# Dropping the meta tokens from the last feed-forward stage, and a new order of work around the two feed-forward starts

### What is the reference?

```python
def swiglu(h, wg, wu, wd):
    return (jax.nn.silu(h @ wg) * (h @ wu)) @ wd
...
    for i in range(DEPTH):
        ...
        if i % N_MIXERS == 0:
            mix, cc = conformer_conv(hn, ...)
        else:
            mix, sc, ss = ssd_mixer(hn, ...)
        h = h + mix
        h = h + swiglu(rmsnorm(h, norm_ffn[i]), ffn_w_gate[i], ffn_w_up[i], ffn_w_down[i])
    return rmsnorm(h, norm_final), ...
...
    hp = jnp.concatenate([meta, x_prompt], axis=1)
    yp, cc_p, sc_p, ss_p = trunk(hp, cc0, sc0, ss0, N_META, *weights)
    y_prompt = yp[:, N_META:]
```

### What was edited?

1. Meta tokens in feed-forward 1. While adding the output projection into third 0, VectorE writes sample tokens 0 to 15 to the columns of the meta tokens (64 to 79). From there on, third 0 of layer 1 is 352 columns (16 to 367): all `dense` products of `pair` and `first_up`, the 4 `plain` blocks of each `fast`, `down`, and the elementwise work on third 0. The sample rows are stored by two transfers.
2. Start of a feed-forward. The fast loop of PE begins after 4 instead of 6 up tiles have been multiplied; `last_sum` and `last_low` move behind all of `first_up`, and the weight differences move out of `fast`, ahead of them. In layer 1, `first_sums(0)` moves before the third gate.
3. End of the state space stage. `out_last(0)` moves behind the chunk loop, the roots of the group norm are taken later in the last chunk, the group norm of the last third comes 4 tiles earlier. VectorE makes low parts only of third 0 between its additions; those of third 1 come after the additions, those of third 2 behind the first fold of the norm. ScalarE squares whole thirds rather than tiles, after tiles 12, 21 and 23.

```diff
+        def part(layer, c):
+
+            skip = META if layer == 1 and c == 0 else 0
+            return slice(c * TC + skip, (c + 1) * TC), slice(0, TC - skip), slice(skip, TC)
...
-            def dense(b, slot, offs, hi, lo, c, ks=None):
-
-                cs = slice(c * TC, (c + 1) * TC)
+            def dense(b, slot, offs, hi, lo, c, ks=None, layer=0):
+
+                cs, bs, _ = part(layer, c)
...
-                            mm = pe.matmul(bank[b][:, 0:TC], w[:, slot, w0:w0 + P], x[:, k, cs],
+                            mm = pe.matmul(bank[b][:, bs], w[:, slot, w0:w0 + P], x[:, k, cs],
...
                     def plain(b, i, ks, start):
-                        block(b, r + i, xhi[:, ks, c0s], xlo[:, ks, c0s], start, not start)
+                        block(b, r + i, xhi[:, ks, c0s], xlo[:, ks, c0s], start, not start, b0s)
...
-                                mm = pe.matmul(bank[q % 6][:, 0:TC], w[:, m * P:(m + 1) * P], x[:, k, c * TC:(c + 1) * TC],
+                                mm = pe.matmul(bank[q % 6][:, bs], w[:, m * P:(m + 1) * P], x[:, k, cs],
...
                 first_up()
-                pe.wait_ge(f_act, g0 + 6)
+                pe.wait_ge(f_act, g0 + 4)
...
-                    if last and c == NCH:
-                        vsum_last(1)
-                        out_last(0)
+                    if last and c == NCH:
+                        vsum_last(1)
                     s3(c)
                 if last:
-                    out_last(1)
-                    out_last(2)
+                    for q in range(3):
+                        out_last(q)
...
                 for q in range(24):
                     c, k, cs = edge_tile(q)
...
-                    sq = act.activation(work_f[c][:, k, :], h[:, k, cs], ACT.Square)
-                    if k == 7:
-                        sq.then_inc(h_sq, 1)
-                    if q == 20:
+                    if q == 19:
                         split(u, 0, done - 4)
+                    for third, at in enumerate((12, 21, 23)):
+                        if q == at:
+                            act.activation(work_f[third], chunk(h, third), ACT.Square).then_inc(h_sq, 1)
...
-                         ((7, lambda: vnorm_b(NG - 1, 2)), (10, lambda: vnorm_c(NG - 1, 2))))
+                         ((3, lambda: vnorm_b(NG - 1, 2)), (8, lambda: vnorm_c(NG - 1, 2))))
...
                 def first_up():
                     for q, (j, c) in enumerate(FIRST_UP):
...
-                        if q < 4:
+                        if layer < q + 1 < 5:
                             first_sums(q)
-                        else:
-                            last_sum(2 * q - 8)
-                            last_sum(2 * q - 7)
-                            last_low(2 * q - 8)
-                            last_low(2 * q - 7)
                         low(0, q, j, c)
+                    differences(0, False)
+                    for k in (0, 2):
+                        last_sum(k)
+                        last_sum(k + 1)
+                        last_low(k)
+                        last_low(k + 1)
...
                     dve.wait_ge(acc_done, A_FFN1 - 24 + q + 1)
-                    dve.tensor_tensor(h[:, k, cs], h[:, k, cs], bank[edge_bank(q)][:, 0:TC], ALU.add).then_inc(res_added, 1)
+                    b = bank[edge_bank(q)]
+                    if c == 0:
+                        dve.tensor_tensor(h[:, k, NS:NS + META], h[:, k, 0:META], b[:, 0:META], ALU.add)
+                        dve.tensor_tensor(h[:, k, META:NS], h[:, k, META:NS], b[:, META:NS], ALU.add)
+                        cs = slice(NS + META, TC)
+                    dve.tensor_tensor(h[:, k, cs], h[:, k, cs], b[:, cs.start - c * TC:TC], ALU.add).then_inc(res_added, 1)
                     if q == 2:
                         vnorm_lo(NG - 1, 1)
-                    if q:
+                    if 0 < q <= KT:
                         edge_low(q - 1, 24, C_FFN + KT)
...
-                    if q == 12:
+                    if q == 8:
                         vnorm_lo(NG - 1, 2)
-                edge_low(23, 24, C_FFN + KT)
+                for q in range(KT, 2 * KT):
+                    edge_low(q, 24, C_FFN + KT)
```

More of the change, by code:

```diff
@@ L645, in _ @@
                 sp.wait_ge(o_row, 2 * t + 2)
[L646 to L647 removed]
+                if t < 8:
+                    sp.dma_start(yp[t * P:(t + 1) * P, :], orow[0:n, t, :]).then_inc(stored, 16)
+                else:
+                    sp.dma_start(ys[META:NS, :], orow[0:NS - META, t, :]).then_inc(stored, 16)
+                    sp.dma_start(ys[0:META, :], orow[NS - META:NS, t, :]).then_inc(stored, 16)
+            sp.wait_ge(stored, 16 * (1 + 1 + DB + 10))
             sp.wait_ge(ct_out, 16 * 8 * NG)
@@ L766, in pair @@
                             pe.wait_ge(res_added, RA_SSD + 24 * (NG - 1) + q + 1)
[L767 to L770, removed]
+                        dense(3 * v + c, v, FULL, xhi, xlo, c, layer=int(n == N_FFN1))
+                        if n == N_FFN1 and c and not v:
+                            norm_sums(n, [c - 1])
+                    if n == N_FFN1 and c == 2:
+                        norm_sums(n, [2])
+                    elif n == N_FFN0 and c:
                         norm_sums(n, [0] if c == 1 else [1, 2])
@@ L896, in first_up, with block @@
                         pe.wait_ge(f_out, o0 + 2 * c + j + 1)
-                        dense(3 * j + c, j, FULL, xhi, xlo, c)
+                        dense(3 * j + c, j, FULL, xhi, xlo, c, layer=layer)
                         if q == 0 and layer == 0:
                             turn_history()
-                def block(b, i, hi, lo, start, stop):
+                c0s, b0s, _ = part(layer, 0)
+                def block(b, i, hi, lo, start, stop, bs=slice(0, TC)):
                     w_h, w_l = ring(i)
@@ L905, in block @@
                         for w, x in ((w_h, hi), (w_h, lo), (w_l, hi)):
-                            mm = pe.matmul(bank[b][:, 0:TC], w[:, k * P:(k + 1) * P], x[:, k], start=start and k == 0 and x is hi and w is w_h,
+                            mm = pe.matmul(bank[b][:, bs], w[:, k * P:(k + 1) * P], x[:, k], start=start and k == 0 and x is hi and w is w_h,
                                            stop=stop and k == 3 and w is w_l)
@@ L1543, in keep_high @@
                     act.wait_ge(f_act, g0 + 6 * f + i + 1)
-                    act.activation(ahi[:, j, c * TC:(c + 1) * TC], actv[i % 2], ACT.Copy).then_inc(f_hi, 1)
+                    cs, bs, _ = part(layer, c)
+                    act.activation(ahi[:, j, cs], actv[i % 2][:, bs], ACT.Copy).then_inc(f_hi, 1)
                 def high(f, i):
@@ L1572, in silu_of @@
                         act.wait_ge(f_out, o0 + 6 + 4 * f + {0: 1, 2: 2, 4: 3, 5: 4}[i])
-                    cs = slice(c * TC, (c + 1) * TC)
+                    cs = part(layer, c)[0]
                     act.activation(sg[:, j, cs], sg[:, j, cs], ACT.Silu).then_inc(f_silu, 1)
                 def first_sums(k):
-                    d, m2, t3 = t_tmp[k % 2]
+                    d, m2, t3 = t_tmp[(k + 1) % 2]
                     b = 24 * layer + 4 * k
@@ L1588, in last_sum @@
                     act.wait_ge(acc_done, a0 + 10)
-                    act.activation(xhi[:, k, c2s], t_tmp[k % 2][0], ACT.Copy).then_inc(t_hi, 1)
+                    act.activation(xhi[:, k, c2s], t_tmp[1][k % 3], ACT.Copy).then_inc(t_hi, 1)
+                if layer == 1:
+                    first_sums(0)
+                    root(n, 2)
+                    split(u0 + 3, 1, A_FFN1 + 6)
                 for q in range(6):
@@ L1599, in ffn @@
                 for q, (j, c) in enumerate(FIRST_UP):
+                    if q == 4:
+                        high(0, 2)
+                        high(0, 3)
                     keep_high(0, q, j, c)
@@ L1612, in ffn @@
                         high(0, 1)
-                    if q >= 4:
-                        last_sum(2 * q - 8)
-                        last_sum(2 * q - 7)
+                    if layer < q + 1 < 5:
+                        first_sums(q)
+                high(0, 4)
+                for k in range(4):
+                    last_sum(k)
                 def body(f, last):
-                    high(f, 2)
-                    high(f, 3)
                     first_product(f, 1)
-                    high(f, 4)
                     high(f, 5)
@@ L1649, in body @@
                         keep_high(f + 1, i, j, c)
+                    if not last:
+                        for i in (2, 3, 4):
+                            high(f + 1, i)
                 with act.Fori(0, FP - 2) as f:
@@ L1775, in group @@
                     vnorm_a(g, 1)
+                far_states(g, NCH)
+                if last:
                     vnorm_c(g, 0)
-                far_states(g, NCH)
                 if not first:
@@ L1815, in chunk_a @@
                     far_states(g, c - 1)
+                if g == NG - 1 and c == NCH:
+                    vnorm_b(g, 0)
```

(68 more changed lines are left out.)

42 lines of the change are left out of this document (20 added, 22 removed).

### What does the profiler show before the change?

The page is one execution under the profiler, slowest core; times in us unless marked ns, Lnnn a source line. Parts: engine busy times, 40 slices in busy tenths (PEclk is TensorE's granted clock), DMA queues, the critical chain, the costliest instruction groups (busy, mean ns, idle before and its releaser), DMA issues.

```text
span 3132.8 us, 51248 instructions
## 1 busy us (share of the span) xinstructions
PE 3055.2 (98%) x18240; PEld 2923.1 (93%) x18240; DVE 1771.9 (57%) x3006; ACT 1112.6 (36%) x2275; POOL 1403.8 (45%) x1297
## 2 busy tenths in 40 slices
PE   7999999999999999999999999999988999999998
PEld 6995899999999998899999999999978999999998
DVE  3006456555555548675665857567587555555554
ACT  4225333222222224354444444444353222222223
POOL 6113354555555551345242442525334555555552
PEclk9999999999999999999999999999999999999999
DMA  4110011111111111212122122212201111111112
GB/s 129 40 41 19 21 48 35 40 54 40 46 48 54 40 40 43 69 52 74 58 67 74 56 71 60 67 56 61 76 29 40 48 46 40 50 44 40 54 51 73
DMA packets 235711, 163.85 MB, mean 52 GB/s; under 512 B 7387, under 2 KB 217363, under 8 KB 235537
## 3 DMA queue, kind: packets, MB, share of 16 engines
q1 hardware_dynamic: 224536, 146.42, 16.0%
q10 hardware_dynamic: 11040, 15.66, 1.4%
HBM read 147.20 MB, written 15.58 MB: 52 GB/s over the span
## 4 chain that ended last, share of the span: by engine, by line
PE 88%; DVE 6%; ACT 3%; POOL 2%; issue 1%; DMA 0%; POOLq 0%; DVEq 0%; SPq 0%; ACTq 0%
PE bank L665 31%; PE bank L906 28%; PE bank L987 15%; PE bank L656 3%; PE bank L1185 2%; PE bank L1190 1%; PE bank L1222 1%; PE bank L1228 1%; PE bank L1191 1%; PE bank L1047 1%; PE bank L810 1%; DVE arena L2331 1%; PE bank L820 1%; PE bank L821 1%; ACT xhi L1404 1%
## 5 line engine op out<-in xcount | busy, mean ns | idle before, releaser
L665 PE MATMUL bank<-xhi,whi 128*128 128x368 f32 x1920 | 650.1, 339 | 16.9 <-POOL xlo L2576 4.4
L665 PE MATMUL bank<-xlo,whi 128*128 128x368 f32 x1920 | 636.3, 331 | 0.0
L665 PE MATMUL bank<-xhi,wlo 128*128 128x368 f32 x1920 | 634.7, 331 | 0.0
L2643 POOL TENSOR_TENSOR wlo<-stage,whi 128x512 fp32r<-128x512 f32 x260 | 349.8, 1359 | 276.7 <-ACT whi L1555 276.7
L906 PE MATMUL bank<-xlo,whi 128*128 128x368 f32 x1200 | 396.2, 330 | 0.0
L906 PE MATMUL bank<-xhi,whi 128*128 128x368 f32 x1200 | 395.3, 329 | 0.0
L906 PE MATMUL bank<-xhi,wlo 128*128 128x368 f32 x1200 | 394.7, 329 | 0.0
L665 PEld LDWEIGHTS bank<-xhi,whi 128*128 128x128 f32 x1920 | 362.9, 189 | 30.6 <-issue 17.1
L2166 DVE TENSOR_TENSOR h<-h,bank 128x368 f32<-128x368 f32 x480 | 257.4, 537 | 212.8 <-PE bank L987 212.8
L2551 POOL TENSOR_TENSOR wlo<-stage,whi 128x1024 fp32r<-128x1024 f32 x72 | 179.5, 2493 | 419.5 <-ACT whi L1367 419.4
L665 PEld LDWEIGHTS bank<-xlo,whi 128*128 128x128 f32 x1920 | 362.5, 189 | 3.4
(11 more groups left out here) (291 smaller groups left out, 6227.3 us busy)
## 6 DMA issues: line engine op xcount, KB each, us to landing
stage<-in_ssd_w_in SPq DMA_DIRECT2D x48, 512.0 KB, 4.2
stage<-in_ffn_w_gate SPq DMA_DIRECT2D x44, 512.0 KB, 4.1
stage<-in_ffn_w_up SPq DMA_DIRECT2D x44, 512.0 KB, 4.2
stage<-in_ffn_w_down SPq DMA_DIRECT2D x44, 512.0 KB, 4.0
stage<-in_cf_w_pw SPq DMA_DIRECT2D x24, 512.0 KB, 4.1
arena<-in_state_ssm SPq DMA_DIRECT2D x16, 512.0 KB, 5.1
out_ss_s<-arena SPq DMA_DIRECT2D x16, 512.0 KB, 3.6
stage<-in_ssd_w_out SPq DMA_DIRECT2D x16, 512.0 KB, 5.4
```

The costliest lines, as they stand in the source:

```text
L665: mm = pe.matmul(bank[b][:, 0:TC], w[:, slot, w0:w0 + P], x[:, k, cs], start=n == 0, stop=n == 3 * len(offs) - 1)
L2643: pool.tensor_tensor(w_l, ring_source(i), w_h.bitcast(F32), ALU.subtract).then_inc(k_lo, 1)
```

### How long did it take before?

| What | Value |
|---|---|
| median time | 3137.76 us |
| profiled execution, time / span | 3134.55 us / 3132.8 us |
| TensorE (PE) busy | 3055.2 us, 98%, 18240 matmuls |
| VectorE / ScalarE / GpSimd busy | 57% / 36% / 45% |
| chain that ended last | PE 88%, VectorE 6%, ScalarE 3%, GpSimd 2% |
| PE idle before the `t_sum` matmuls of both layers (page, part 5) | 16.2 us, released by VectorE L2075 |
| granted clock over the run | 0.992 |

### What was predicted before the run?

TensorE was taken to bound the kernel, busy 500 of 500 us in feed-forward 1's steady part. The terms 10.8 + 8.5 + 1.7 + 4 + 2 gave 27 us off, so 3111 us, range 3102 to 3122.

### What happened to the run time?

The edit saved 0.77% of the run time.

The kernel after takes 3112.95 us (median of 4 runs, 3112.65 to 3113.79) against 3137.56 us before in the same set of runs: a ratio of 0.9923 with a 95% interval of 0.9911 to 0.9935, or 24.6 us less. The profiled execution after took 3112.78 us, its span is 3111.0 us; the profiled execution before was a short one of its kind (3134.55 us), so the two traces differ by 21.8 us.

The account below looks back on a forecast made before the run.

Parts of the forecast that it names:

- The width: Feed-forward 1, third 0: 1536 matmuls narrowed by 16 columns, 7 ns each if pace follows duration; 10.8 us off.
- The start of feed-forward 1: TensorE's 10.1 us wait before the first sums' product there: about 8.5 us back, matmuls no longer behind the last sums.
- The 1.7 us for the clock: Feed-forward 1, 132 matmuls behind the wait: slowed 2 us at granted clock 0.87, most to return; 1.7 us in the sum.
- The start of feed-forward 0: Same wait before the first sums' product in feed-forward 0, 6.1 us: about 4 us to return.
- The state space end: State space stage's end, 6.2 us of waits before output tiles: 2 us off from reordered additions and an earlier last-third norm.
- The cost that was feared: State space stage's end: the first output tile no longer fills a wait; counted against the gain, no size of its own.
- The strongest way to a slower kernel: Weight loads set the pace, narrowing gives nothing, late low parts delay gate products: about 3146 us; slower by over 0.2%: 0.03.
- The low parts of the last two thirds: Part of the slower case: now behind additions and a fold, they delay gate products longer than the start wins.

### Why was the prediction right?

The forecast was 3111 us (3102 to 3122) and the time is 3112.95 us. The main cause of the gain, and the largest single one, is the narrower third 0 of feed-forward 1: 1536 matmuls of 352 in place of 368 columns. With the old order of work put back in all three places (both starts of the feed-forwards, the last chunk, the output tiles), so that little but this part was left, the kernel took 3126.57 us against 3137.60, 11.0 us less; with this part alone undone it took 10.6 us more than after. The reorderings together are worth the other 13.6 us, about 6.3 at the starts of the feed-forwards and by difference 7.3 at the end of the state space stage. The sum came out right, and three of its terms did not: 27 us were forecast and 24.6 measured, with the starts of the feed-forwards put 8.2 us too high (14.2 for 6.0) and the end of the state space stage 5.5 us too low (2 for 7.5). That these errors cancel is luck; the width is the term that was understood.

- The width was put at 10.8 us, from durations: 330 ns at 368 columns, 394 ns at 512, so 7 ns for 16 columns, on the condition that the pace follows the duration. It does at these widths: the distance between two starts is 167.5 ns at 368 columns and 160.8 at 352, 6.7 ns apart, which is 10.3 us over 1536 matmuls. This step held, in mechanism and in size.

- The start of feed-forward 1 was put at 10.2 us (8.5 of the 10.1 us wait, 1.7 of a lower clock behind it). The wait became 3.7 us: 6.4 back. The first sums are four rounds of sums of thirds that VectorE makes for the first product. Before, TensorE waited for them and for the last sums behind them; now the product does begin right behind the fourth round (ready at 2389.9 us, begun at 2390.04). The step that failed is that this round would be ready a little earlier than before, since one round was moved ahead: it came 54.8 us behind the first gate product (2335.08 us) in place of 54.4 (2342.14 to 2396.5). The trace shows why: VectorE made the fourth round while GpSimd worked on weights. VectorE in the kernel after, timeline (start, us, engine, line, operation, out<-in), first three lines of the third round and then the same lines of the fourth:

```profile
2380.51 0.60 DVE L2063 SCALAR_TENSOR_TENSOR arena<-h,params,arena 128x368 f32<-128x368 f32 x1
2381.03 0.60 DVE L2065 SCALAR_TENSOR_TENSOR t_sum<-arena,params,t_sum 128x368 fp32r<-128x368 f32 x1
2381.55 0.54 DVE L2067 SCALAR_TENSOR_TENSOR t_sum<-arena,t_sum 128x368 fp32r<-128x368 f32 x1
...
2384.88 1.52 DVE L2063 SCALAR_TENSOR_TENSOR arena<-h,params,arena 128x368 f32<-128x368 f32 x1
2386.33 1.60 DVE L2065 SCALAR_TENSOR_TENSOR t_sum<-arena,params,t_sum 128x368 fp32r<-128x368 f32 x1
2387.85 1.60 DVE L2067 SCALAR_TENSOR_TENSOR t_sum<-arena,t_sum 128x368 fp32r<-128x368 f32 x1
```

  GpSimd in the same kernel and view:

```profile
2384.58 1.43 POOL L2685 TENSOR_TENSOR wlo<-arena,whi 128x512 fp32r<-128x512 f32 x1 [8.22 <-ACT whi L1569]
2385.97 1.56 POOL L2685 TENSOR_TENSOR wlo<-stage,whi 128x512 fp32r<-128x512 f32 x1
2387.49 1.55 POOL L2702 TENSOR_TENSOR arena<-arena,stage 128x512 f32<-128x512 f32 x1
```

  The three operations that fall into GpSimd's 4.5 us take 1.52, 1.60 and 1.60 us; the same lines took 0.60, 0.60 and 0.54 us one round earlier. That is 3.0 us of the 3.7 that are left. In the kernel before, GpSimd began the low parts of these weights at 2396.2 us, as the fourth round was finished (2396.5 us), and slowed only the last sums behind it. With the old starts put back it began them at 2390.04 us, and the same three operations, just ahead of that, took their short times again (line numbers are one lower in this kernel):

```profile
2388.30 0.60 DVE L2062 SCALAR_TENSOR_TENSOR arena<-h,params,arena 128x368 f32<-128x368 f32 x1
2388.82 0.59 DVE L2064 SCALAR_TENSOR_TENSOR t_sum<-arena,params,t_sum 128x368 fp32r<-128x368 f32 x1
2389.33 0.53 DVE L2066 SCALAR_TENSOR_TENSOR t_sum<-arena,t_sum 128x368 fp32r<-128x368 f32 x1
```

  Not all of the 3.0 us is new: the first round met other GpSimd work in both kernels and lost 4.0 us there before and 2.6 after, which leaves about 1.6 us net. The 1.7 us for the clock did not return either. The 132 matmuls behind the wait took 23.6 us (2390.04 to 2413.66) in place of 24.27, and 48 of them are narrower, which is 0.3 of the 0.6 us; the granted clock from 2390.00 to 2413.60 was 0.93, against 0.91 behind the wait before (2404.50 to 2428.80). And the earlier start has a price: TensorE reaches the first pass before its weights have low parts, and waits 1.75 us before `down`. With the old starts put back the kernel took 3119.21 us, 6.3 us more; by its trace feed-forward 1 accounts for 4.3 us of that, 6.5 lost up to the first product and 2.2 won behind it.

- The start of feed-forward 0 was put at 4 us, of the 6.1 us wait before its first sums' product. The wait did fall by 5.0 us (6.10 to 1.07), but the first pass then waits 0.89 us and 1.82 us for low parts of weights made by GpSimd. With the old starts put back this stage lost 5.1 us and won back 3.4 behind it: 1.7 us net. The failing step is the same: a wait was counted as gone, and what stands next in line for the same matmuls, the weights, was left out.

- The state space end was put at 2 us and gave 7.5 (from 51.4 to 43.8 us between the last chunk's first transposes and the first gate product of feed-forward 1). The step that failed is a term that was left out: the sum took up the 6.2 us of waits before the output tiles (2.7 us of them went) and not the wait of 3.5 us ahead of them, before the output transposes of the last chunk but one, which is gone. With the old last chunk put back, that wait is there again and the stretch is 5.9 us longer; with the old tile order put back, the 4.4 us wait for the last third's low part is there again and it is 4.7 us longer; with both it is 8.0 us longer. The cost that was feared, that the first output tile no longer fills a wait, is real: it now waits 1.8 us for its own low part.

- The strongest way to a slower kernel was that weight loads, as busy as the matmuls, set the pace. Undoing the width alone brought the pace back from 3027 to 2982 matmuls in 500 us, so they do not. The low parts of the last two thirds, moved behind the additions, hold up little or nothing: no wait of TensorE around the gate products is for them, the one wait before the first gate product, for which the profile names no releaser, is 2.26 us long after and 2.10 before, and with the old order the stretch of the gate products was 2.0 us longer.

What stays open: how the two parts at the state space end share their 8.0 us. Singly undone they cost 5.9 and 4.7 us there. That both shorten one chain of ScalarE and VectorE work ahead of the same tiles is argued from the order of the waits; no run took that chain apart. Nor did any run move GpSimd's work on the weights by itself: that it slows VectorE is read from the times of the same operations with and without GpSimd's work beside them.

### What carries over to other kernels?

Where TensorE is busy without a gap, as it was here (500 of 500 us), the gain from narrower matmuls can be sized from the change in the distance between two starts times their number (6.7 ns times 1536, 10.3 us; 10.6 to 11.0 measured). Where it waits, the length of the wait is not yet the gain (10.1 us of wait gave 4.3 us here): ask what the same matmuls would wait for next (here the weights' low parts), and whether the work falls beside that of another engine that slows it. When a chain is to be shortened, add up all waits from its first to its last link, not only those before the instruction that the change names.

### What was not expected of the hardware?

VectorE operations with two inputs in SBUF took as long as the GpSimd operations that they met: 1.52 to 1.60 us in place of 0.54 to 0.60, beside GpSimd operations of 1.43 to 1.56 us. With GpSimd's work behind them they took 0.53 to 0.60. By the Trainium skill, page "SBUF — State Buffer", section "Who interferes with whom", a VectorE instruction with two SBUF inputs and a GpSimd instruction that reads SBUF contend, and the port pair that VectorE and GpSimd share is an exclusive lock. The trace agrees, with the numbers above.

The granted clock takes its lower level (1.2 GHz) behind some waits and not behind others of the same length. Behind the 3.29 us wait at 448.90 us in the kernel after, nine matmuls start 0.306 us apart in place of 0.168, 1.2 us lost (granted clock 0.50 from 448.90 to 451.90 us); behind the same wait before, none (1.00 from 447.76 to 451.00). Before the last unit the wait was 1.94 us after and 2.17 us before, and here too the kernel after shows it (granted clock 0.55 from 3073.31 to 3077.10 us) and the kernel before does not (1.00 from 3096.55 to 3099.50): the timeline of TensorE after, then before.

```profile
3073.79 0.63 PE L1063 MATMUL bank<-wlo,ahi 128*128 128x512 f32 x1
3074.22 0.63 PE L1063 MATMUL bank<-whi,alo 128*128 128x512 f32 x1
```

```profile
3096.89 0.39 PE L1047 MATMUL bank<-wlo,ahi 128*128 128x512 f32 x1
3097.12 0.40 PE L1047 MATMUL bank<-whi,alo 128*128 128x512 f32 x1
```

Two starts are 0.43 us apart in the one and 0.23 in the other, and the last stretch of the kernel after is 1.4 us longer (37.69 and 36.25 us). Of the seven traces five show the longer one (37.65 to 37.73 us), before and the kernel with the width alone the shorter. What decides it stays open; a wait of 2 to 3 us had a price there that differed by 1 to 1.5 us between traces.
